# Even stage: the second column half of the output product as three rounded passes

**Profiler page.** How to read it: one execution, slowest core, us unless ns; L and a number is a source line. 1 busy time by engine, 2 the same in 40 slices (tenths; PEclk the granted TensorE clock), 3 DMA queues, 4 the chain that set the end, 5 groups by cost and what they waited for, 6 DMA issues and landing times.

```text
span 1437.0 us, 19484 instructions
## 1 busy us (share of the span) xinstructions
PE 1109.3 (77%) x8553; PEld 629.3 (44%) x8553; DVE 465.4 (32%) x943; ACT 323.1 (22%) x618; POOL 87.9 (6%) x116
## 2 busy tenths in 40 slices
PE   8999756698485656999985656666655799989998
PEld 7656312264131211897731211112111289744997
DVE  5636203101110100777720100100100077566774
ACT  4512110000310000374210000000000046433640
POOL 2311100000000000040120000000000000000100
PEclk9999978889788878999997888878787899999999
DMA  9949999999999999848999999999999964213720
GB/s 375 400 176 352 423 428 427 427 428 426 427 426 429 427 427 422 374 164 352 413 393 426 428 429 426 429 429 426 426 428 428 422 276 154 70 63 140 303 104 30
DMA packets 42699, 501.27 MB, mean 349 GB/s; under 512 B 6398, under 2 KB 7892, under 8 KB 13432
## 3 DMA queue, kind: packets, MB, share of 16 engines
q1 hardware_dynamic: 37440, 492.78, 82.0%
q10 hardware_dynamic: 3112, 5.96, 1.2%
q0 software_dynamic: 2064, 1.30, 0.3%
HBM read 498.92 MB, written 1.10 MB: 348 GB/s over the span
## 4 chain that ended last, share of the span: by engine, by line
DMA 44%; PE 39%; DVE 8%; ACT 5%; SPq 2%; issue 1%; POOL 1%; DVEq 0%; ACTq 0%; POOLq 0%
DMA weight_ring<-in_moe_w_gate_up 29%; DMA weight_ring<-in_u_down 11%; PE bank L1410 6%; PE bank L369 5%; PE bank L1440 3%; PE bank L370 3%; PE bank L372 3%; PE bank L371 3%; DMA weight_ring<-in_u_ctx_kv 2%; PE bank L632 2%; SPq L555 2%; DMA weight_ring<-in_u_last 2%; PE bank L1059 1%; PE bank L1853 1%; DVE weight_ring_rounded L410 1%
## 5 line engine op out<-in xcount | busy, mean ns | idle before, releaser
L1410 PE MATMUL bank<-weight_ring,expert_tokens 128*32 128x512 f32 x1952 | 290.7, 729 | 170.1 <-DMA weight_ring<-in_moe_w_gate_up 165.1
L1410 PEld LDWEIGHTS bank<-weight_ring,expert_tokens 128*32 128x32 f32 x1952 | 62.4, 122 | 371.3 <-DMA weight_ring<-in_moe_w_gate_up 211.0
L1440 PE MATMUL bank<-weight_ring,actT 128*32 128x256 f32 x1760 | 140.7, 478 | 60.0 <-DMA weight_ring<-in_u_down 51.7
L1644 DVE TENSOR_TENSOR act<-silu,bank 128x256 f32<-128x256 f32 x32 | 13.5, 420 | 399.1 <-ACT silu L1759 399.1
L1440 PEld LDWEIGHTS bank<-weight_ring,actT 128*32 128x32 f32 x1760 | 65.1, 132 | 126.5 <-DMA weight_ring<-in_u_down 55.6
L1759 ACT ACTIVATE silu<-bank 128x256 f32<-128x256 f32 x32 | 12.3, 384 | 452.4 <-PE bank L1410 452.4
L1658 DVE COPY expert_outs<-bank 32x256 f32<-32x256 f32 x60 | 25.1, 418 | 230.6 <-PE bank L1440 229.6
L410 DVE TENSOR_TENSOR weight_ring_rounded<-weight_ring,weight_ring_rounded 128x1024 fp32r<-128x1024 f32 (+1 forms) x76 | 89.3, 1235 | 14.3 <-ACT weight_ring_rounded L394 14.1
L394 ACT CAST weight_ring_rounded<-weight_ring 128x1024 fp32r<-128x1024 f32 (+1 forms) x72 | 70.0, 1046 | 19.5 <-DMA weight_ring<-in_u_qkv 8.8
L1776 ACT COPY expert_outs<-bank 32x256 f32<-32x256 f32 x60 | 21.9, 365 | 209.5 <-PE bank L1440 208.8
L524 POOL TENSOR_TENSOR norm_rstd<-norm_var,minus_half 128x1 f32<-128x1 f32 x12 | 12.1, 1008 | 844.2 <-DVE norm_var L1693 647.6
(11 more groups left out here) (523 smaller groups left out, 1849.7 us busy)
## 6 DMA issues: line engine op xcount, KB each, us to landing
weight_ring<-in_moe_w_gate_up SPq DMA_DIRECT2D x122, 2048.0 KB, 36.6
weight_ring<-in_u_down SPq DMA_DIRECT2D x55, 2048.0 KB, 37.1
weight_ring<-in_u_ada SPq DMA_DIRECT2D x9, 2048.0 KB, 7.8
weight_spare<-in_moe_w_gate_up SPq DMA_DIRECT2D x6, 2048.0 KB, 40.0
weight_spare<-in_u_down SPq DMA_DIRECT2D x5, 2048.0 KB, 41.1
weight_ring<-in_u_last SPq DMA_DIRECT2D x16, 512.0 KB, 32.6
weight_ring<-in_u_lru SPq DMA_DIRECT2D x4, 2048.0 KB, 22.2
weight_spare<-in_u_ada SPq DMA_DIRECT2D x3, 2048.0 KB, 12.2
```

Of the source, the lines that this page charges most:

```text
L1410: last = pe.matmul(up[CAP * j:CAP * (j + 1), :], B.xs[:, t, e * CAP:(e + 1) * CAP], w[:, t % 2, :, j, :], start=(t == 0), stop=(t == T - 1))
L1440: last = pe.matmul(K[3][CAP * q:CAP * (q + 1), 0:QC], B.actT[i][:, s, j * CAP:(j + 1) * CAP], w[:, jj, s, q, :], start=(j == 0 and s == 0) ...
```

**Old kernel.**

| | us |
|---|---|
| median of 3 runs (lowest to highest) | 1438.95 (1438.36 to 1439.72) |
| the profiled execution's own time | 1438.28 |
| its span in the trace | 1437.0 |
| TensorE busy | 1109.3 (77%) |
| VectorE busy | 465.4 (32%) |
| ScalarE busy | 323.1 (22%) |

**Computes.**

```python
y_gla = rms_norm(o_gl, gla_norm_g).reshape(B, n, GLA_V_W) * silu(gg_l)      # 256 x 512
...
y_mla = o_ml * silu(mg_l)                                                    # 256 x 512
y_lat = einsum('bne,ed->bnd', concatenate([y_gla, y_mla], -1), w_out)        # 256 x 1024 by 1024 x 1024
...
x = layer_norm_2(DEEPNORM_ALPHA * x + gate * y_lat, post_ln_g, post_ln_b)
```

**Modification.** The column half c = 0 stays in float32. For c = 1 the weights `even_out1` are split in four pieces of 1024 columns (cast on ScalarE and subtraction on VectorE, at the ends of their rounds 10 to 13), and the eight tiles of `yT` are split too (tiles 4 to 7 within or behind the rounds, tiles 0 to 3 in the steps of the linear attention after the gated outputs); each of its 16 parts is then three rounded passes. The parts with tiles 0 to 3 keep their eight places between the rounds, two a place, but go by column half first: four places for c = 0, then four for c = 1. The rounded and rest buffers lie where dead buffers of the linear attention were.

```diff
@@ -2295,14 +2295,27 @@
             last.then_inc(*sig.tell("projected", ("even", job), *free))
 
         self.even_order("tensor", run, None, self.linear_tensor(), self.latent_tensor())
-        _, banks, y, y_event, names, _ = self.even_out()
-        w = self.out_weights(names)
         for half in range(H):
             for c in range(2):
                 for j in range(GH, T):
-                    pe.wait_ge(*sig.after(*y_event(j)))
-                    last = self.out_step(banks[2 * half + c], y, w[c], j, half)
-                last.then_inc(*sig.tell("out_product", ("out_product", "even", half, c), ("free", names[c])))
+                    last = self.even_out_tensor(half, c, j)
+                last.then_inc(*sig.tell("out_product", ("out_product", "even", half, c), ("free", f"even_out{c}")))
+
+    def even_out_tensor(self, half, c, j):
+
+        sig, pe, B = self.sig, self.pe, self.B
+        rows, bank = slice(half * P, (half + 1) * P), B.bank[self.EVEN_OUT[2 * half + c]]
+        shape = lambda w: w.rearrange("p (t c) -> p t c", t=T)
+        if j == 0:
+            pe.wait_ge(*sig.after(*((("o_gla", 0), ("o_gla", 1), ("gla_y", 1), ("gla_y", 3))[2 * half + c])))
+        if c == 0:
+            pe.wait_ge(*sig.after("arrived", "even_out0"))
+            pe.wait_ge(*sig.after(*(("gla_y", j) if j < GH else ("mla_y", j - GH))))
+            return self.product(bank, (B.yT[:, j, rows], None), (shape(self.plain("even_out0"))[:, j], None), j == 0, j == T - 1)
+        pe.wait_ge(*sig.after("weights", "even_out1", j // 2))
+        pe.wait_ge(*sig.after("even_y_rest", j))
+        lo = shape(B.slot_r[B.place_of["even_out1"]])
+        return self.product(bank, (B.even_y_hi[:, j, rows], B.even_y_lo[:, j, rows]), (shape(B.even_w_hi)[:, j], lo[:, j]), j == 0, j == T - 1)
 
     def even_narrow_tensor(self, w, h):
 
@@ -2326,11 +2339,34 @@
         for half, last in enumerate(run(self.WEIGHTS_REST, ckr)):
             last.then_inc(*sig.tell("projected", ("even", f"ckr{half}"), ("free", "even_narrow"), ("free", "even_narrow_hi")))
 
-    def even_out(self):
-
-        B = self.B
-        return ("even", [B.bank[i] for i in self.EVEN_OUT], (B.yT, None), lambda j: ("gla_y", j) if j < GH else ("mla_y", j - GH),
-                ("even_out0", "even_out1"), (("o_gla", 0), ("o_gla", 1), ("gla_y", 1), ("gla_y", 3)))
+    def even_y_high_scalar(self, j):
+
+        sig, a, B = self.sig, self.a, self.B
+        a.wait_ge(*sig.after(*(("gla_y", j) if j < GH else ("mla_y", j - GH))))
+        a.copy(B.even_y_hi[:, j, :], B.yT[:, j, :]).then_inc(*sig.tell("scalar_moved", ("even_y_high", j)))
+
+    def even_y_rest_vector(self, j):
+
+        sig, v, B = self.sig, self.v, self.B
+        v.wait_ge(*sig.after("even_y_high", j))
+        v.tensor_tensor(B.even_y_lo[:, j, :], B.yT[:, j, :], B.even_y_hi[:, j, :], ALU.subtract).then_inc(
+            *sig.tell("vector_moved", ("even_y_rest", j)))
+
+    def even_out_high_scalar(self, i):
+
+        sig, a, B = self.sig, self.a, self.B
+        c = slice(i * UNIT // 4, (i + 1) * UNIT // 4)
+        a.wait_ge(*sig.after("arrived", "even_out1"))
+        a.wait_ge(*sig.after("squares", "gla"))
+        a.copy(B.even_w_hi[:, c], self.plain("even_out1")[:, c]).then_inc(*sig.tell("weights_rounded", ("rounded", "even_out1", i)))
+
+    def even_out_rest_vector(self, i):
+
+        sig, v, B = self.sig, self.v, self.B
+        c, place = slice(i * UNIT // 4, (i + 1) * UNIT // 4), B.place_of["even_out1"]
+        v.wait_ge(*sig.after("rounded", "even_out1", i))
+        v.tensor_tensor(B.slot_r[place][:, c], B.slot[place][:, c], B.even_w_hi[:, c], ALU.subtract).then_inc(
+            *sig.tell("weights_split", ("weights", "even_out1", i)))
 
     def even_take(self, job):
 
@@ -2361,6 +2397,7 @@
                     v.tensor_copy(*self.even_take(j)).then_inc(*sig.tell("vector_moved", ("even_taken", j)))
 
         self.even_order("vector", run, self.split_weights_vector, self.linear_vector(), self.latent_vector())
+        self.even_y_rest_vector(T - 1)
         self.split_weights_vector("odd_sv", pieces=(2, 3))
         self.gated_residual_vector("even", [K[i] for i in self.EVEN_OUT], B.even_gate, B.even_tmp)
 
@@ -2523,10 +2560,12 @@
                     last.then_inc(*sig.tell("mixed", ("gla_turned", pair)))
         for _ in range(2):
             yield
-        for half in range(H):
-            for j in range(GH):
-                self.out_part_tensor(*self.even_out(), half, (j,))
-                yield
+        for c in range(2):
+            for half in range(H):
+                for j in (0, 2):
+                    self.even_out_tensor(half, c, j)
+                    self.even_out_tensor(half, c, j + 1)
+                    yield
 
     def linear_vector(self):
         sig, v, B, K = self.sig, self.v, self.B, self.B.bank
@@ -2618,6 +2657,10 @@
                 v.wait_ge(*sig.after("even_taken", "gg0" if t < 2 else "gg2"))
                 v.scalar_tensor_tensor(B.yT[:, t, :], K[pair][:, (t % 2) * S:(t % 2 + 1) * S], self.column("gla_g", 0), B.ggT[:, t, :],
                                        ALU.mult, ALU.mult).then_inc(*sig.tell("gla_y", ("gla_y", t)))
+        for _ in range(3):
+            yield
+        for t in range(GH):
+            self.even_y_rest_vector(t)
 
     def linear_scalar(self):
         sig, a, B, K = self.sig, self.a, self.B, self.B.bank
@@ -2659,6 +2702,10 @@
         a.wait_ge(*sig.after("ada_stored", 0))
         a.dma_start(B.even_gate, self.rows_dram[0][0, 2 * D:3 * D].partition_broadcast(P)).then_inc(
             *sig.tell("gate0_row_loaded", ("gate_row", "even"), by=16))
+        for _ in range(2):
+            yield
+        for t in range(GH):
+            self.even_y_high_scalar(t)
 
     def linear_pool(self):
         yield
@@ -2831,6 +2878,10 @@
                 v.wait_ge(*sig.after("even_taken", "mg0" if j < 2 else "mg2"))
                 v.tensor_tensor(B.yT[:, GH + j, :], K[7][:, j % 2 * S:(j % 2 + 1) * S], B.mgT[:, j, :], ALU.mult).then_inc(
                     *sig.tell("mla_y", ("mla_y", j), ("free", "latents")))
+            if 10 <= n < 14:
+                self.even_out_rest_vector(n - 10)
+            if n in (8, 12, 16):
+                self.even_y_rest_vector(GH + n // 4 - 2)
             if n == NB + 1:
                 self.split_weights_vector("odd_sv", pieces=(0, 1))
             yield
@@ -2886,6 +2937,10 @@
                     a.wait_ge(*sig.after("values_lat", (h - 4) // 2))
                 a.copy(B.pT_lat[h % 4][:, :, half * P:(half + 1) * P], self.latent_bank("t", i).rearrange("p (a b) -> p a b", a=KT)).then_inc(
                     *sig.tell("scalar_moved", ("pT_lat", i)))
+            if 10 <= n < 14:
+                self.even_out_high_scalar(n - 10)
+            if n in (7, 11, 15, 19):
+                self.even_y_high_scalar(GH + n // 4 - 1)
             if n == NB - 2:
                 self.split_weights_scalar("odd_sv", pieces=(0, 1))
             yield
@@ -3341,6 +3396,10 @@
     B.ke, B.qe, B.kend, B.qb = ([M.take(f"{n}{dd}", 2, S) for dd in range(2)] for n in ("ke", "qe", "kend", "qb"))
     B.o_gla, B.gla_junk = M.take("gla_out", H, GH * GV), M.place("gla_squares", flat_at, [H, GH * GV])
     B.gla_ss, B.gla_r = M.take("gla_ss", H * GH), M.take("gla_r", H * GH)
+    M.at = flat_at
+    B.even_w_hi, (_, B.even_y_lo) = M.take_both("even_out1_hi", UNIT)[1], M.take_both("even_y_lo", T, S)
+    B.even_y_hi = M.place("even_y_hi", h_at, [T, S], F32R)
+    assert M.at <= M.size
     M.at = ring + TAIL_SLOT * UNIT
     B.cq, B.ckr = M.take("cq", H, QR), M.take("ckr", H, CKR)
     B.latT, B.krT = M.take("latT", KEYS), M.take("krT", KEYS)[0:MR, :]
```

**Outcome.** The edit hardly moved the run time (+0.47%).

| us | before | after |
|---|---|---|
| median of 6 runs (lowest to highest) | 1438.93 (1438.36 to 1439.80) | 1445.31 (1444.97 to 1446.37) |
| the profiled execution's own time | 1438.28 | 1445.01 |
| its span in the trace | 1437.0 | 1443.5 |
| TensorE busy | 1109.3 | 1103.9 |
| VectorE busy | 465.4 | 472.7 |

The ratio after to before is 1.0047, 95% interval 1.0037 to 1.0057: the change costs about 6.4 us. TensorE is busy for 5 us less, the other two engines together for 13 us more.

The account below looks back on a forecast made before the run. TensorE was taken to set the pace in rounds 10 to 13 until the splitting closes a loop between ScalarE and VectorE; about 8 us lost and 2 won back gave 1444.8 us, range 1441.0 to 1448.5.

Parts of the forecast that it names:

- A round of 5.1 us: Rounds 10 to 13: cast and subtraction join the chain from maximum to maximum, so a round takes 5.1 us instead of 3.0.
- Round 10 hides its share: Round 10 has the values product beside it and hides its share; rounds 11 to 13 lose about 2.1 us each.
- Five rests in round 12 lose 1.8 us: Round 12: the rests of five tiles, some 0.35 us each on VectorE, lose 1.8 us more.
- About 8 us lost: Rounds 11 to 13: TensorE stalls at its transposes with nothing to fill the gap, about 8 us lost.
- About 2 us won back ahead of the first token half's end: Output product: three passes save about 0.19 us on each of 16 parts, some 2 us before the first token half ends.
- The odd stage simply starts later: Odd stage, behind the first token half: bound by TensorE, it and its loads simply start later.
- The strongest way to the other side: Casts run ahead of the exponentials' chain and VectorE's slack takes the subtractions: about 1436.5 us; faster was given 0.07.

**Why the prediction was right.**

**The main cause.** The change makes the kernel 6.4 us slower because it puts a cast on ScalarE and the subtraction that needs it on VectorE into the same round of the latent attention (one head, one token half), in a place where they close a loop: VectorE's row maximum, ScalarE's exponential, copy and cast, VectorE's subtraction and scaling, and the next maximum each wait for the one before, because they need it or because they stand behind it in their engine's order. With the change the four rounds 10 to 13 take 21.40 us instead of 14.14. With the four casts placed one round earlier, and every other instruction in its place, they take 15.45 us, and the whole kernel 1439.24 us beside 1438.61 before (ratio 1.0005, 0.9996 to 1.0015): that placement was worth nearly the whole loss. The work is not too much: VectorE is busy for 12.36 us of those rounds with the change and for 12.16 with the casts moved.

The Trainium skill says of ScalarE's, VectorE's and GpSimd's queues that they are strict FIFO (PSUM — Partial Sum Buffer, "Engine vs sequencer instructions"). The trace agrees: VectorE stands 2.27 us before a subtraction in round 12 (1299.76 to 1302.03), although the probabilities that it scales next have been ready since the exponential of round 11 (1294.92 to 1295.61).

**A round of 5.1 us.** The prediction summed the loop from one round of the kernel before: 2.17 us from the maximum to the end of ScalarE's copy, 1.05 for the cast, 1.22 for the subtraction, 0.65 for scaling and waits. Two of the three rounds measure 4.88 us, 0.2 less: in round 11 the cast starts 0.11 us before the copy ends (1296.07 and 1296.18), and scaling and waits take 0.52 us (1298.37 to 1298.89). The cast measured 1055 ns and the subtraction 1225.

**Round 10 hides its share.** The prediction held that round 10 loses nothing, because the product with the values stands beside it on TensorE. Right: the maximum of round 11 is 0.15 us late, and so was that of round 10 already. While TensorE works on the values product (1.88 us) and the two parts of the output product behind it, 1289.25 to 1293.11, the first of the four pieces of the weights is cast (1290.98 to 1292.03) and most of it subtracted (1292.06 to 1293.29).

**Five rests in round 12 lose 1.8 us.** These are the subtractions that split five feature tiles. They take 1.76 us on VectorE, and the round is 1.67 us longer than its neighbours.

**About 8 us lost.** The values product of round 14 comes 7.87 us late in the chain that ended last. First the kernel before, then the kernel after:

```profile
1300.30 1.72 PE bank L369 x4
...
1303.31 1.88 PE bank L2759 x16
1305.19 1.91 PE bank L369 x4
```

```profile
1311.18 1.88 PE bank L2806 x16
...
1315.96 0.23 PE bank L370
...
1317.35 0.46 PE bank L2793 x4
```

Of the 7.87 us, 0.15 stood before round 10, so 7.72 are lost. The total is nearer than its terms, and that is partly luck. The rounds and rests lose 7.26 (21.40 against 14.14), less than the 8.1 of the prediction's terms. The other 0.46 the prediction did not have: before, the transposes ahead of that values product began before the maximum of round 14 (1302.71 and 1302.91); now they wait for the scaling and begin after it (1310.55 and 1310.32).

**About 2 us won back ahead of the first token half's end.** This term, what the three passes save, was too large: 1.43 us were won (7.87 lost, 6.44 left). With all the splitting kept and the products in float32 again, the kernel took 1446.82 us and its trace from round 10 on was 1.35 us longer than with the change, so the gain was measured by itself. A part is the product of one feature tile for one token half and one column half. The prediction priced a float32 part at 0.88 us from a chain piece of sixteen instructions that stands behind a values product; such a piece holds some 0.2 us more (two float32 parts take 1.91 us there, and 1.72 behind transposes, as the lines from before show). Behind transposes two parts in three passes take 1.39 us (1315.96 to 1317.35), so a part saves 0.165 us instead of 0.19. Ten parts lie between the end of the loss and the end of the first token half, which makes 1.65; some 0.2 us of it is gone again at the last transposes, which take 0.64 us in the chain instead of 0.45. Of the 16 parts of the changed column half, the six that do not count are two that TensorE ran between its waits and four of the second token half. As the loss was put some 0.4 us too high and the gain some 0.6 us too high, the two misses nearly cancel: 5.85 us more were forecast, 6.4 measured.

The Trainium skill has true float32 go through the array in four passes (FP8 and Floating Point Precision, "TensorE Precision Notes"). The trace agrees roughly: the 0.86 us of a float32 part are 3.7 times the 0.23 us of a rounded pass.

**The odd stage simply starts later.** The prediction let nothing of the delay be caught up. Right: the first token half ends 6.44 us later and the span 6.5; the loads that wait for the last latent product are issued at 1322.98 instead of 1315.84 and hold nobody up.

**The strongest way to the other side, 1436.5 us if the casts ran ahead of the chain.** With the four casts moved one round earlier the kernel took 1439.24 us. The casts did get out of the way, but the five rests still made round 12 last 4.20 us, and rounds 10 to 13 took 1.31 us more than before, which eats the gain of 1.4. The price of that rival, some 2.4 us below the time before, leaves no room for the rests.

A fall of TensorE's clock, which the prediction did not name, changed nothing here. With the change the granted clock was 0.50 from 1301 to 1303 us, after a pause of 1.88 us, and four float32 instructions took 3.15 us instead of 1.88; but TensorE still waited 1.65 us for the scaling afterwards, so the slow stretch lay inside a wait. With the products in float32 again and all the splitting kept, the same four instructions ran at a granted clock of 1.00 in 1.88 us, and that round was as long as with the change, 6.55 us; there the clock fell a round later, and that round was as long too, 4.87 us against 4.88.

**What to carry to other kernels.**

When work is put into the slack of engines that run in rounds, ask for each added instruction what it waits for and what stands behind it in its engine's order; two instructions that each fit the slack can cost the sum of both engines' rounds if one waits for the other within the same round. The remedy is a lag: let the producer run one round ahead of the consumer, and check the same of every producer before moving a consumer forward. Two engines that are each half idle while the rounds grow longer can be the sign of such a loop: here VectorE was busy for 12.36 and ScalarE for 10.32 of 21.40 us.

**What the runs showed of the hardware that was not expected.**

A pause of TensorE of about 1.9 us among dense work was in some places followed by half the granted clock, the lower of its two levels (1.2 GHz), and in others not. With the change a pause of 1.88 us was followed, about a microsecond after its end, by a granted clock of 0.50 that was hidden in a later wait; later pauses of 1.65 and 1.99 us were not followed by any fall. With the casts moved and the tiles' rests spread the fall came after a pause of 1.94 us and was exposed: a float32 pair of parts took 2.87 us in the chain instead of 1.72 and the scores 1.42 instead of 0.86, 1.7 us in all, about as much as the pause itself. With the products in float32 again and all the splitting kept, the clock stayed at 1.00 after a pause of 1.89 us and fell to 0.50 during a later one of 3.34 us. With the casts alone moved the one pause was 1.45 us, and the clock stayed at 1.00. What decides between these cases was not tried.
